# Delta rule of a three-layer kernel: which 64x64 blocks TensorE is given, and in which order

### Which function is being tuned?

```python
def wkv7_scan(r, w, k, v, kk, a, reverse):
    ...
    def step(state, inp):
        r_t, w_t, k_t, v_t, kk_t, a_t = inp
        sa = jnp.einsum('bhvk,bhk->bhv', state, -kk_t)
        state = (state * w_t[:, :, None, :]
                 + sa[..., :, None] * (kk_t * a_t)[..., None, :]
                 + v_t[..., :, None] * k_t[..., None, :])
        y = jnp.einsum('bhvk,bhk->bhv', state, r_t)
        return state, y

    _, ys = lax.scan(step, state0, xs, reverse=reverse)
    return jnp.moveaxis(ys, 0, 1)
```

### What was edited?

- The inverse updates are issued interleaved: a block of XT·Y and one of Y·XT for each half in turn, with outputs placed so that the four (input half, output half) pairs of the 128x128 array come in turn. For this the L·X product is written to the other half than the one that it is read from, and XT starts from a product of its own, (beta, alpha), which TensorE makes beside (alpha, beta); VectorE masks it out of PSUM instead of masking the copy of LT. The first triangle product now also waits for that mask of both directions, as it uses the same PSUM bank.
- The products of the triangles MT and N2 with the values are cut into the three nonzero 64x64 blocks of each triangle. They come in two groups, the second behind the inverse update of direction 0 and behind a wait for the ends of the first group.
- The state is multiplied for two heads at a time: one product of 128 columns in place of two of 64 (for MT, whose output halves are swapped, one product for each half).
- N1 stays one 128x128 product for each head.

```diff
         for first_chunk in (True, False):
             chunk = [0, 1] if first_chunk else [1, 0]
             cols = [slice(c * P, c * P + P) for c in chunk]
-            with stage() as (block, (lt_done, x0_done, extra_done, w, *each)):
+            with stage() as (block, (lt_done, x0_done, extra_done, blocks_done, *each)):
                 (lt_ready, cross_ready, level_in, x_ready, xt_ready, y_done, y_copied, x_done, xt_done, masked, g_done,
                  early_ready, u_done, sa_ready, late_done, late_ready, y_ready, state_ready,
                  x0_masked) = (each[2 * i:2 * i + 2] for i in range(19))
@@ -1828,13 +1828,26 @@
 
                 @block.tensor
                 def _(pe):
-                    def blocks_of(d, bank, left, right, counted):
+                    def block(d, bank, to, left, right, of, at):
+                        return nc.tensor.matmul(ps[half_rows(to), bank, at * HALF:(at + 1) * HALF],
+                                                left[half_rows(of), at, :], right[half_rows(of), at, :], start=True,
+                                                stop=True)
+
+                    def lower_product(d):
                         for at in range(NH):
                             for b in range(2):
-                                r = half_rows(b)
-                                last = nc.tensor.matmul(ps[r, bank, at * HALF:(at + 1) * HALF], left[r, at, :],
-                                                        right[r, at, :], start=True, stop=True)
-                        last.then_inc(counted, 1)
+                                last = block(d, Y_BANK[d], 1 - b, Lm[d], X[d], b, at)
+                        last.then_inc(y_done[d], 1)
+
+                    def inverse_products(d, last_level):
+                        for at in range(NH):
+                            for b in range(2):
+                                if not last_level:
+                                    x_last = block(d, X_BANK[d], b, XT[d], Y[d], 1 - b, at)
+                                last = block(d, XT_BANK[d], 1 - b, Y[d], XT[d], 1 - b, at)
+                            if at == NH - 1 and not last_level:
+                                x_last.then_inc(x_done[d], 1)
+                        last.then_inc(xt_done[d], 1)
 
                     def extra(lv, q):
 
@@ -1850,17 +1863,45 @@
                                                         right[r, d, j, cols[d]], start=True, stop=True)
                         last.then_inc(extra_done, 1)
 
-                    def with_state(d, bank, left, matrix, ends):
-
+                    def of_states(bank, left, swapped):
+
+                        for d in range(2):
+                            both_heads = states[d][:, :, :].rearrange("p (q j) e -> p j q e", q=2)
+                            for j in range(4):
+                                for b in range(2) if swapped else (None,):
+                                    r = slice(0, P) if b is None else half_rows(1 - b)
+                                    tokens = cols[d] if b is None else slice(cols[d].start + b * HALF,
+                                                                             cols[d].start + (b + 1) * HALF)
+                                    nc.tensor.matmul(ps[r, bank[d], :].rearrange("p (q j e) -> p j q e", q=2, e=HD)[:, j],
+                                                     left[:, d, j, tokens], both_heads[:, j], start=(j == 0), stop=False,
+                                                     skip_group_check=True)
+
+                    def block_of_values(bank, matrix, d, h, s, t, swapped, begin):
+                        at = place_of(h)
+                        return nc.tensor.matmul(ps[half_rows(1 - t if swapped else t), bank[d], at * HD:(at + 1) * HD],
+                                                matrix[d][half_rows(s), at, t * HALF:(t + 1) * HALF],
+                                                v_tok[half_rows(s), chunk[d], h * HD:(h + 1) * HD], start=begin, stop=False,
+                                                skip_group_check=True)
+
+                    def first_blocks(bank, left, matrix, swapped):
+
+                        if not first_chunk:
+                            of_states(bank, left, swapped)
                         for h in range(NH):
-                            at = place_of(h)
-                            dst = ps[:, bank, at * HD:(at + 1) * HD]
-                            if not first_chunk:
-                                nc.tensor.matmul(dst, left[:, d, h // 2, cols[d]], states[d][:, at, :],
-                                                 start=(h == 0), stop=False, skip_group_check=True)
-                            last = nc.tensor.matmul(dst, matrix[d][:, at, :], v_tok[:, chunk[d], h * HD:(h + 1) * HD],
-                                                    start=(h == 0 and first_chunk), stop=ends, skip_group_check=True)
-                        return last
+                            begin = first_chunk and h == 0
+                            last = [block_of_values(bank, matrix, d, h, s, t, swapped, begin)
+                                    for d, s, t in ((1, 1, 0), (0, 0, 0), (0, 1, 1))]
+                        for ins in last:
+                            ins.then_inc(blocks_done, 1)
+
+                    def second_blocks(bank, matrix, swapped, term):
+
+                        pe.wait_ge(blocks_done, 3 * term)
+                        for h in range(NH):
+                            block_of_values(bank, matrix, 1, h, 0, 0, swapped, False)
+                            second = block_of_values(bank, matrix, 1, h, 1, 1, swapped, first_chunk and h == 0)
+                            first = block_of_values(bank, matrix, 0, h, 0, 1, swapped, False)
+                        return first, second
 
                     for d in range(2):
                         for h in range(NH):
@@ -1868,13 +1909,14 @@
                                                     beta[rows(h), d, h // 2, cols[d]],
                                                     alpha[rows(h), d, h // 2, cols[d]], start=True, stop=True)
                         last.then_inc(lt_done, 1)
-                        for h in range(NH):
-                            for b in range(2):
-                                mine = slice(chunk[d] * P + b * HALF, chunk[d] * P + (b + 1) * HALF)
-                                last = nc.tensor.matmul(
-                                    ps[half_rows(b), 4 * d + 2 + h % 2, h // 2 * HALF:(h // 2 + 1) * HALF],
-                                    alpha[rows(h), d, h // 2, mine], beta[rows(h), d, h // 2, mine], start=True,
-                                    stop=True)
+                        for j in range(4):
+                            for n, (left, right) in enumerate(((alpha, beta), (beta, alpha))):
+                                for h in (2 * j, 2 * j + 1):
+                                    for b in range(2):
+                                        mine = slice(chunk[d] * P + b * HALF, chunk[d] * P + (b + 1) * HALF)
+                                        last = nc.tensor.matmul(
+                                            ps[half_rows(b ^ n), 4 * d + 2 + h % 2, (4 * n + j) * HALF:(4 * n + j + 1) * HALF],
+                                            left[rows(h), d, j, mine], right[rows(h), d, j, mine], start=True, stop=True)
                         last.then_inc(x0_done, 1)
                     for lv in range(len(LEVELS)):
                         for d in range(2):
@@ -1882,46 +1924,49 @@
                                 pe.wait_ge(cross_ready[d], 1)
                             pe.wait_ge(level_in[d], lv + 1)
                             pe.wait_ge(x_ready[d], lv + 1)
-                            blocks_of(d, Y_BANK[d], Lm[d], X[d], y_done[d])
+                            lower_product(d)
                             if lv == 0 and d == 0:
                                 for e in range(2):
                                     pe.wait_ge(x0_masked[e], 2)
+                                    pe.wait_ge(xt_masked[e], 1)
                                 extra(0, 0)
                         if lv in (1, 2):
                             extra(lv, 0)
                         elif lv == 3:
                             for d in range(2):
                                 pe.wait_ge(masked[d], 6)
-                                with_state(d, G_BANK[d], alpha, MT, False).then_inc(g_done[d], 1)
+                            first_blocks(G_BANK, alpha, MT, True)
                         elif lv == LAST:
-                            for d in range(2):
-                                with_state(d, X_BANK[d], rho, N2, False)
+                            first_blocks(X_BANK, rho, N2, False)
                         for d in range(2):
                             pe.wait_ge(y_copied[d], lv + 1)
                             pe.wait_ge(xt_ready[d], lv + 1)
-                            if lv < LAST:
```

(36 more changed lines are left out.)

### Where does the old version spend its time?

The page is one execution under the profiler, slowest core; times in us unless marked ns, Lnnn a source line. Parts: engine busy times, 40 slices in busy tenths (PEclk is TensorE's granted clock), DMA queues, the critical chain, the costliest instruction groups (busy, mean ns, idle before and its releaser), DMA issues. The chain is left out here.

```text
span 2070.1 us, 33334 instructions
## 1 busy us (share of the span) xinstructions
PE 1850.1 (89%) x12234; PEld 1385.3 (67%) x12234; DVE 1476.1 (71%) x2579; ACT 1005.2 (49%) x2031; POOL 463.3 (22%) x463
## 2 busy tenths in 40 slices
PE   5978999988987777777889999889999999989998
PEld 5844887844442222222259999769998899968997
DVE  7665555787777667766567667877678887888666
ACT  3445212554554445444355555466556555546554
POOL 1010220144554434443410001002123331110000
PEclk8988999899999999999999999799999999989999
DMA  8880001599999999999966556125556556425553
GB/s 337 285 292 4 3 3 52 191 420 420 421 421 422 421 421 421 421 421 417 421 233 194 192 193 231 51 81 183 185 191 224 177 183 194 132 94 182 190 187 99
DMA packets 103119, 497.36 MB, mean 240 GB/s; under 512 B 11873, under 2 KB 16353, under 8 KB 69858
## 3 DMA queue, kind: packets, MB, share of 16 engines
q1 hardware_dynamic: 65458, 226.82, 32.4%
q0 software_dynamic: 36864, 268.45, 31.2%
q10 hardware_dynamic: 688, 0.65, 0.1%
HBM read 494.83 MB, written 1.05 MB: 240 GB/s over the span
## 5 line engine op out<-in xcount | busy, mean ns | idle before, releaser
L255 PE MATMUL ps<-srcs,wh 128*128 128x512 f32 x2000 | 707.9, 395 | 7.1 <-DVE srcs L269 1.7
L2331 PE MATMUL ps<-row,diag 128*128 128x512 f32 x1024 | 498.5, 622 | 114.5 <-ACT diag L2443 112.8
L257 PE MATMUL ps<-srcs,wl 128*128 128x256 f32 x2000 | 564.6, 282 | 0.0
L237 DVE TENSOR_TENSOR wl<-ring,wh 128x1024 fp32r<-128x1024 f32 x362 | 458.2, 1270 | 95.3 <-ACT wh L231 94.1
L2331 PEld LDWEIGHTS ps<-row,diag 128*128 128x128 f32 x1024 | 183.0, 193 | 417.8 <-ACT diag L2443 254.5
L2550 DVE CUSTOM_DVE_ANT_0 row<-row,h_tok 128x1024 f32<-128x1024 f32 x256 | 313.4, 1225 | 190.0 <-DMA row<-in_peer_uv,experts 178.1
L255 PEld LDWEIGHTS ps<-srcs,wh 128*128 128x128 f32 x2000 | 376.6, 188 | 89.9 <-issue 7.2
L231 ACT ACTIVATE wh<-ring 128x1024 fp32r<-128x1024 f32 x362 | 378.8, 1051 | 70.6 <-PE ps L257 42.0
L257 PEld LDWEIGHTS ps<-srcs,wl 128*128 128x128 f32 x2000 | 379.1, 190 | 2.5 <-issue 2.4
L2242 POOL DMA_INDIRECT row<-in_peer_uv,experts x256 | 285.2, 1114 | 379.7 <-PE ps L2331 339.5
L2436 ACT ACTIVATE acts<-dots 128x1 f32<-128x1 f32 x256 | 51.8, 202 | 326.7 <-DVE dots L2550 325.9
(11 more groups left out here) (557 smaller groups left out, 2241.9 us busy)
## 6 DMA issues: line engine op xcount, KB each, us to landing
ring<-in_stream SPq DMA_DIRECT2D x378, 512.0 KB, 3.4
alpha<-in_ada_late SPq DMA_DIRECT2D x10, 512.0 KB, 6.7
beta<-in_ada_late SPq DMA_DIRECT2D x10, 512.0 KB, 5.8
kappa<-in_ada_late SPq DMA_DIRECT2D x10, 512.0 KB, 6.3
row<-in_peer_uv,experts POOLq DMA_INDIRECT x256, 15.0
bias<-in_attn_bias SPq DMA_DIRECT2D x8, 256.0 KB, 7.6
w<-in_cmp_w SPq DMA_DIRECT2D x1, 2048.0 KB, 7.2
mats<-in_mats SPq DMA_DIRECT2D x1, 1216.0 KB, 7.5
```

Source lines behind the costliest of these rows:

```text
L237: nc.vector.tensor_tensor(wl[:, n % PAIRS, :], ring[:, tile % RING, :], wh[:, n % PAIRS, :].bitcast(F32), ALU.subtract).then_inc(tiles_fre ...
L255: nc.tensor.matmul(out, wh[:, n, cols], source.rearrange("p a t -> p (a t)"), start=start, stop=stop, skip_group_check=True)
L257: return nc.tensor.matmul(out[:, 0:S], wl[:, n, cols], source[:, 0, :], start=False, stop=stop, skip_group_check=True)
L2331: last = nc.tensor.matmul(y_part(t, half), diag[:, s % DIAGS, :], row[:, s % ROWS, D + half * 512:D + (half + 1) * 512], start=(slot == 0) ...
```

### How long did it take before?

| | |
|---|---|
| median of three runs | 2077.42 us (2072.35 to 2078.99) |
| the profiled execution: its own time | 2071.91 us |
| its span in the trace | 2070.1 us |
| TensorE busy | 1850.1 us (89%) |
| VectorE busy | 1476.1 us (71%) |
| ScalarE busy | 1005.2 us (49%) |
| GpSimd busy | 463.3 us (22%) |

### What did the forecast say?

The prediction took the chunks to be bound by how fast TensorE takes small products. Its terms, 10 + 5 + 2.5 - 2.5 - 1 = 14 us saved, gave 2063 us, range 2055 to 2072.

### What happened to the run time?

Faster: a run takes 1.2% less time than it did.

The changed kernel takes 2048.78 us (median; 2047.98 to 2055.63) beside 2074.89 us before, a ratio of 0.9883 (95% interval 0.9849 to 0.9917). Run again beside the kernel before, it took 2056.0 us against 2075.76 us: a ratio of 0.9911 (0.9890 to 0.9931). Single launches of the kernel before lay between 2067.73 and 2078.99 us, so a difference of medians is known to some 4 to 7 us only (the intervals above); the two chunks, the only stage whose instructions change, can be read more sharply from the traces.

A forecast was written before the change was run, and what follows sets the result against it.

The forecast's parts named there:

- the inverse updates: In the chunks' levels: 1024 passes on four pairs of halves, 20 ns each for 30, saving 10 us.
- the triangles' blocks: Values' products of MT and N2: 96 block passes, 1.9 to 2.9 us for 3.7, four times; saving 5 us.
- the states: State products, two heads at a time: rho's passes halve, alpha's stay as many but fill half the array; saving 2.5 us.
- later starts: Chunk starts: XT's own products and the first triangle's wait for both masks cost about 1.2 us per chunk, 2.5 us.
- VectorE's 1 us: In the levels: faster products leave VectorE, with about 5.5 us of work per level, little slack; cost 1 us.
- The wait between the two groups of blocks: In the triangles' products: should cost nothing, since an inverse update lies between the groups.
- The strongest way to slower: Blocks sharing an output half do not overlap: inverse gains nothing, value blocks near 60 ns, starts lose 3 us; about 2088 us; slower 0.02.

### Why was the prediction right in direction and wrong in size?

The forecast was 2063 us (2055 to 2072), as the sum of 10 us from the inverse updates, 5 from the triangles' blocks, 2.5 from the states, less 2.5 for later starts and 1 for VectorE. Measured were 2048.78 us, and 2056.0 us when run again, which lies just inside the range.

**The step that failed** is the size of the sum's terms: 14 us were forecast, and the traces of the changed stage, the two chunks, give 18.7. The later starts, 2.5 us in the sum, cost nothing; the triangles and the states gave 9.8 us for 7.5; VectorE's 1 us did not show; the updates gave 8.9 for 10. What bounds the stage, TensorE's pace of small products, was right. The rest of the miss of the first median is its starting point and scatter (below).

**The main cause.** The change made TensorE's small products cheaper, by letting blocks go to more pairs of array halves in turn and by multiplying the state for two heads at once, in a stage that TensorE bounds: the two chunks went from 127.7 to 109.0 us. The values' part alone (cut triangles, states of two heads, on the old kernel) took them to 117.9 us, so 9.8 of the 18.7 us. The new placement of the inverse's halves with its own start of XT, but with the updates still one run after the other, took them to 111.6, 6.3 more; the alternating order gave the last 2.6. Placement and XT's start were not tried apart from each other; in the traces some 4.5 of the 6.3 us are the updates at full clock (3.36 us a level for 3.88), which the placement changes, and 1.5 the clock of one update.

**The updates: 10 us forecast, 8.9 measured, by two errors that nearly cancel, which is luck.** The price of a pass on four pairs of halves was read as 20 ns, from a row of 32 passes that lasted 0.63 us to the next row's start. That includes the hand-over to the next shape; in a long run a pass costs 15 ns (1.96 us for 128, 3.88 before). Eight such levels would be worth 15 us. But the forecast knew only semaphores as waits. At that pace TensorE runs out of instructions: it stands still 6.0 us, where before it did not (7.5 us from one product's start to the next). With the updates one run after the other, "issue" falls to 0.5 us and the chunks grow by only 2.6 us. All stalls, 35 in six traces, come at multiples of 256 instructions from each other; when 32 passes were added ahead, a stall moved some 31 passes forward among the products, on the same raster. Each ends 1.2 to 1.6 us after a packet of the instruction queue has ended. Where stalls follow each other, at 238.34, 242.40 and 246.33 us, 256 instructions take 4.0 us, while TensorE would do 128 passes of the updates in 1.96 us. The trace has one packet of the instruction queue between the first two of these:

```profile
DMA packets 1, 0.02 MB, mean 5 GB/s; under 512 B 0, under 2 KB 0, under 8 KB 0
## 3 DMA queue, kind: packets, MB, share of 16 engines
q8 instruction: 1, 0.02, 2.5%
```

(the DMA view of the changed kernel from 238.9 to 242.40 us). The packet lasts from 239.59 to 240.97 us, so the 4.0 us are 1.2 from the end of the first stall to the packet's start, 1.4 for the packet and 1.4 from its end to the end of the next stall. Behind every one of the 35 stalls the next packet starts 1.0 to 1.9 us later, so the instructions seem to come late because they are asked for late. The trace does not say what a packet holds; why none comes earlier, and what fills the time behind its end, stays open. The Trainium skill ("Runtime: NRT & Kernel Launch", section "Instruction fetch mechanics") says that instructions come in blocks of 16 KiB, 256 instructions, and that crossing a block's end is mostly hidden: the raster of 256 agrees, and at seven of the 24 crossings in the changed kernel's chunks the crossing is not hidden, at 0.2 to 1.6 us each.

**The triangles and the states: 7.5 us forecast, 9.8 measured.** The 96 block passes that replace a triangle's 32 were put at 20 to 30 ns; three pairs of halves gave 20 ns (0.98 us for 48), so 1.9 us for 3.72, four times. The states (products of alpha and of rho with the state) were taken to gain mostly where two heads halve rho's passes. rho does gain that way (3.71 us with one head at a time, 1.99 with two). alpha gains as much, though its passes stay as many: what counts there is that its products go to the two output halves in turn (2.06 us with 64 passes of one head, 1.90 with 32 of two; half of 7.28 before). On the old kernel, where the halves are not swapped, two heads at once gave as much (1.98 us).

**The starts: 2.5 us of cost forecast, none measured.** From a chunk's first product to its first update it was 9.1 and 10.1 us before and is 9.2 to 9.3 now. XT's extra products do take TensorE 0.5 us more per direction, and the first triangle product waits 1.6 us for the masks. But the wait of 0.9 us for the masks before each chunk's first L·X product is gone, and VectorE's mask of XT got shorter: reading PSUM it takes 0.68 us each time, where the mask of the copy took 1.22 us on average (two of four near 1.8). In the second chunk the first update also ran at a granted clock of 0.69 before, behind a wait of 2.12 us for XT, and at 1.00 after: 5.43 against 1.96 us, of which 1.5 us (5.43 less the 3.88 of an undisturbed level) is the clock, counted above with the updates. That the change is its cause is not shown: when the changed kernel was run again, the first update of its first chunk ran at 0.57 and took 3.28 us.

**VectorE: 1 us of waits forecast.** Inside the levels no wait of TensorE for VectorE shows in the list of waits; the only idle time listed there is that of the instruction stalls. VectorE's work per level was 5.2 us of 8.1 before (put at about 5.5). The wait between the two groups of blocks cost nothing that shows, as forecast.

**The zero point.** The forecast subtracted from 2077.42 us, the median of three runs; the later medians of the same kernel are 2073.16 to 2075.76. The chunks explain 18.7 us of the change, which lies within the interval of the first comparison's 26 us (17 to 31 us), and run again the two kernels lay 19.8 us apart in medians. So of the 14 us between the forecast and the first median, 4.7 are mis-sized terms, 2.5 the zero point, and the rest is scatter of stages that the change leaves alone. The traces show where: the chunks of the changed kernel start at 206.19 us in one and at 210.96 in another, while what follows the chunks takes 1732.4 to 1733.9 us in every trace, before and after.

**The strongest way to slower,** that blocks with a common output half do not overlap, is ruled out by the 15 ns of the four-pair runs, in which every second block shares the output half of the one before it. The Trainium skill ("TensorEngine Tiling (Array Packing)", section "Key Properties") says that different tiles can load weights and multiply in parallel; the traces agree, with 60 ns a pass on one pair (1.91 us for 32 when the inverse is applied), 30 on two, 20 on three and 15 on four.

### What carries over to other kernels?

Read the price of a small product from the steady part of a long run, not from a short row up to the next one of another shape, and ask how many pairs of array halves the runs alternate between, also across the seam of two runs. When products get that short, count instructions too: idle time marked "issue" on a raster of 256 instructions means that a further gain in pace will be partly given back. A gain of 1% is best sized from the stage's own span in the trace, because launches of one kernel here differ by half a per cent.

### What did the hardware show that was not expected?

- TensorE stalled for want of instructions in runs of 64x64 products, 0.2 to 1.6 us at a time, and only at multiples of 256 instructions from each other, 1.2 to 1.6 us behind the end of a packet of the instruction queue; about 4.0 us for 256 was the pace where stalls followed each other.
- Products of 128x64 weights with 64 columns cost 32 ns a pass when the output halves alternate, against 114 to 116 ns for 128x128 weights with the same columns.
- Two runs on different pairs of halves overlap at their seam: 3.36 us instead of 3.88 for a level's updates, with the order inside each run as before.
